# V of the dilated stages projected straight into token rows by a strided stationary operand, in place of projecting it transposed and turning it back on TensorE

## The chip, the cores and the metric

One NeuronCore of a Trainium2 chip runs the whole layer. The metric is the device time of one execution in microseconds (us), the median of the runs shown.

## The reference, cut to what matters

The layer has 1024 channels, one sequence of 512 tokens, and weights in float32. From the normed input `h` (512 x 1024) one wide matrix makes q, k and v of 24 window heads (three groups of 8, dilations 1, 4, 16), q, k and v of 8 differential heads, and gates. What the change touches is how v of the window groups with dilation 4 and 16 is made and laid out.

```python
proj = h @ w_in
qa, ka, va, za, qd, kd, vd, zd, gm = jnp.split(proj, points, axis=-1)
...
for g, (win, dil) in enumerate(zip(DSW_WINDOWS, DSW_DILATIONS)):   # (128,512,2048), (1,4,16)
    o_g, lse_g = dilated_window_attention(qa[:, :, sl], ka[:, :, sl], va[:, :, sl], win, dil)
...
def dilated_window_attention(q, k, v, window, dilation):
    # query at position p attends keys p + m*dilation, |m| <= window/(2*dilation)
    ...
    s = jnp.einsum('bnishe,bnjshe->bnshij', qb, kw) * (Dh ** -0.5)
    p = jnp.exp(s - m)
    o = jnp.einsum('bnshij,bnjshe->bnishe', p / den, vw)
```

## The kernel before, in words

**Numbers.** Every float32 operand of a product is cut in two parts that sum to it, hi (rounded to fp32r) and lo (the rest), and each product is three matmuls: hi·hi, hi·lo, lo·hi (`PASSES`, line 484).

**The plan.** `plan()` (line 83) lists blocks of 256 output columns, each of which is cut in tiles, and gives every tile its ticks. A tick is 12 matmuls with 512 moving columns or 24 with 256. There are ten stages: stages 0 and 1 are the window group of dilation 1, stages 2 and 3 that of dilation 4, 4 and 5 that of dilation 16 (`group_of`, line 56), and 6 to 9 are the differential heads. A stage computes its blocks q, k and v and, woven between these products, the attention steps of the stage before it: scores at one tick, the transposition of the probabilities (`trans`) at the next, probabilities times v (`pv`) one later. Each engine walks over the same ticks in a loop of its own and meets the others by semaphores.

**A q or k tile** is 128 output columns of the projection by all 512 tokens: the stationary operand is a 128x128 piece of the weights, the moving one is `h_hi` or `h_lo` with 512 columns; 8 k-slices by 3 passes are 24 matmuls over 2 ticks. ScalarE copies it out (`rope_copy`), four DMAs swap half heads, GpSimd and VectorE rotate it (lines 689, 1059, 1065), and the result is put in class order for stages 2 to 5 by a strided write of VectorE: tokens with the same position mod 4 stand together (`in_order`, line 455).

**A `v` tile** (stages 0, 1, 6 to 9) is 128 tokens by 256 output columns: the stationary operand is a piece of `h`, the moving one 256 columns of the weights; 24 matmuls in one tick, four tiles to a block (lines 1444 to 1447). ScalarE writes its hi part (line 833), VectorE its lo part (line 1079), straight from the PSUM bank.

**A `vt` tile** (stages 2 to 5) is computed like a q tile: 128 columns of v by 512 tokens, transposed, 24 matmuls of 512 columns in two ticks, two tiles to a block. ScalarE copies it into class order in `head_sums` (line 827), TensorE turns four 128x128 squares of it in the PSUM bank `turned` (`vt_turn`, line 1406), ScalarE and VectorE write hi and lo of v (lines 883 and 1136). The turn of tile j is put at the tick given by `vt_at` (line 165), at the end of that tick, behind its projection products. The bank `turned` is shared with all other transpositions, and their order is numbered in `turned_no` (lines 190 to 201).

**PSUM.** Projection tiles rotate over four banks: tile u waits until tile u-4 has left its bank (`bank_free`, line 1414). The two vt tiles and the four v tiles of a block take the same four ticks, so nothing else in the plan moves.

**The other engines around it.** SyncE queues the loads of weights (`load_half`) and the swaps; ScalarE and GpSimd cut each half block of weights (lines 775 and 665); VectorE takes maxima, rotations and the lo parts. All of them work beside TensorE.

The few lines of the product loop that matter:

```python
if tile.kind == "v":
    dst = proj[:, tile.u % 4, 0:BW]
    left = (h_hi, h_lo)[a][:, k, tile.j * P:(tile.j + 1) * P]
    right = w[b][:, k % 4, :]
else:
    dst = proj[:, tile.u % 4, :]
    left = w[a][:, k % 4, tile.j * P:(tile.j + 1) * P]
    ...
    right = (h_hi, h_lo)[b][:, k, :]
```

Of the kernel before, what the change touches and what calls it, by code (L numbers as in the profile page):

```python
# [20 lines left out]
ACT = mybir.ActivationFunctionType  # L21
# [6 lines left out]
P = 128  # L28
# [27 lines left out]
def group_of(stage):  # L56

    return stage // 2 if stage < N_WIN else 3
# [24 lines left out]
def plan():  # L83

    blocks, stage_block = [], []
    for n in range(N_WIN):
        c = n * BW
        stage_block.append(len(blocks))
        blocks += [Block("q", n, "in", QA + c, KT), Block("k", n, "in", KA + c, KT),
                   Block("vt" if group_of(n) else "v", n, "in", VA + c, KT)]  # L90
    for n in range(N_WIN, STAGES):
# [43 lines left out]
def build(nc, x, c, positions, w_ada, b_ada, norm_pre, w_in, lambda_q1, lambda_k1, lambda_q2,  # L135
# [28 lines left out]
    mix_turn_at = by_tick(range(NT), lambda tt: free_turn(mix_tick[tt] + 4))  # L164
    vt_at = by_tick([t for t in tiles if t.kind == "vt"], lambda t: free_turn(t.last + (1 if t.j else 2)))
    G_TICK = 14
# [24 lines left out]
    for t in range(LAST_TICK + 1):  # L191
        for s in trans_at(t):
            turned_no["step", s.s] = len(turned_no)
        for s in y_at(t):
            turned_no["y", s.hd] = len(turned_no)
        for tt in mix_turn_at(t):
            turned_no["ya", tt] = len(turned_no)
        for i in gate_row_at(t):
            turned_no["gate", i] = len(turned_no)
        for tile in vt_at(t):  # L200
            turned_no["vt", tile.u] = len(turned_no)

# [5 lines left out]
    v_no = ordinals("v")  # L208
    vt_no = ordinals(("vt",))
    vt_tiles = [t for t in tiles if t.kind == "vt"]  # L210
    tanh_no = ordinals(("zd", "za", "ga", "gb"))
# [37 lines left out]
    v_of = {t.which: v_no[t.u] for t in tiles if t.kind == "v"}  # L249
    vt_of = {t.which: t.u for t in tiles if t.kind == "vt"}  # L250

# [3 lines left out]
    with ExitStack() as ctx:  # L255
# [139 lines left out]
        v_hi_done = sem("v_hi_done")  # L395
        vt_copied = sem("vt_copied")
        vt_hi_done = sem("vt_hi_done")
        tanh_done = sem("tanh_done")
# [68 lines left out]

        def vt_parts(half, tile):

            return stage_mem(tile.which)["v"][:, :, half, tile.j * P:(tile.j + 1) * P]  # L470

# [281 lines left out]
        def _(act):  # L753
# [60 lines left out]
            def leave_bank(tile):  # L814
# [7 lines left out]
                act.wait_ge(proj_done, tile.u + 1)  # L822
                if tile.kind == "vt":
                    n = vt_no[tile.u]
                    if n >= 2:
                        act.wait_ge(t_filled, turned_no["vt", vt_tiles[n - 2].u] + 1)
                    nc.scalar.activation(head_sums[:, tile.j, :].rearrange("p (c i) -> p c i", c=4),
                                         bank.rearrange("p (i c) -> p c i", c=4), ACT.Copy).then_inc(vt_copied, 1)
                elif tile.kind == "v":
                    if tile.which >= 2:  # L830
# [46 lines left out]

            def vt_hi(tile):

                if tile.which >= 2:  # L880
                    act.wait_ge(pv_done, last_step[tile.which - 2] + 1)
                act.wait_ge(t_filled, turned_no["vt", tile.u] + 1)
                nc.scalar.activation(vt_parts(0, tile), turned[:].rearrange("p (c e) -> p c e", c=4),
                                     ACT.Copy).then_inc(vt_hi_done, 1)

            def head_squares(s):
# [21 lines left out]
            for t in range(8, LAST_TICK + 1):  # L908
# [11 lines left out]
                for s in trans_at(t):  # L920
                    turned_hi(s)
                for tile in vt_at(t):
                    vt_hi(tile)
                for tt in mix_at(t):
# [37 lines left out]
        def _(dve):  # L962
# [170 lines left out]

            def vt_lo(tile):
                dve.wait_ge(vt_hi_done, vt_no[tile.u] + 1)
                tt_(vt_parts(1, tile), turned[:].rearrange("p (c e) -> p c e", c=4), vt_parts(0, tile).bitcast(F32),
                    ALU.subtract).then_inc(t_read, 1)

            def copy_sums(s):
# [69 lines left out]
            for t in range(8, LAST_TICK + 1):  # L1209
# [27 lines left out]
                for s in pv_at(t):  # L1237
                    if s.last or s.group == 3:
                        copy_sums(s)
                    if s.last and s.group == 3:  # L1240
                        peak(s)
                for tile in vt_at(t):
                    vt_lo(tile)
                for s in y_at(t):
# [49 lines left out]
        def _(pe):  # L1294
# [61 lines left out]
            def pv(s):  # L1356
                pe.wait_ge(t_read, turned_no["step", s.s] + 1)
                if s.head == 0 and s.part == 0:
                    if s.stage in v_of:
                        pe.wait_ge(v_lo_done, v_of[s.stage] + 1)  # L1360
                    else:
                        pe.wait_ge(t_read, turned_no["vt", vt_of[s.stage]] + 1)
                if COPIED_BEFORE[s.s] and (s.group == 3 or s.part == 0):
# [37 lines left out]

            def vt_turn(tile):
                turn_bank(("vt", tile.u))
                pe.wait_ge(vt_copied, vt_no[tile.u] + 1)
                for m in range(NT):
                    ins = nc.tensor.transpose(turned[:, m * P:(m + 1) * P], head_sums[:, tile.j, m * P:(m + 1) * P], ident[:])
                ins.then_inc(t_filled, 1)

            def gate_sum(i):
# [4 lines left out]
            def bank_free(u):  # L1414

                if u < 4:
                    return
                old = tiles[u - 4]
                if old.kind in "qk":
                    pe.wait_ge(rope_copied, rope_no[old.u] + 1)  # L1420
                elif old.kind == "v":
                    pe.wait_ge(v_lo_done, v_no[old.u] + 1)
                elif old.kind == "vt":
                    pe.wait_ge(vt_copied, vt_no[old.u] + 1)
                elif old.kind in ("zd", "za"):
                    pe.wait_ge(z_done, z_no[old.u] + 1)
                elif old.kind in ("ga", "gb"):
                    pe.wait_ge(tanh_done, tanh_no[old.u] + 1)
                else:
                    pe.wait_ge(ab_mixed, MIXED[old.u])  # L1430

            def products(tile, ks):

                nk = tile.block.nk
                for k in ks:
# [7 lines left out]
                    for n, (a, b) in enumerate(PASSES):  # L1443
                        if tile.kind == "v":
                            dst = proj[:, tile.u % 4, 0:BW]
                            left = (h_hi, h_lo)[a][:, k, tile.j * P:(tile.j + 1) * P]
                            right = w[b][:, k % 4, :]
                        else:
                            dst = proj[:, tile.u % 4, :]
                            left = w[a][:, k % 4, tile.j * P:(tile.j + 1) * P]  # L1450
                            if tile.kind == "a":
                                right = ya[b][:, k, :]
                            elif tile.kind == "b":
                                right = yd_at(b, k)
                            else:
                                right = (h_hi, h_lo)[b][:, k, :]
                        ins = mm(dst, left, right, start=k == 0 and n == 0, stop=k == nk - 1 and n == 2)  # L1457
# [46 lines left out]
            for t in range(8, LAST_TICK + 1):  # L1504
# [15 lines left out]
                for i in gate_row_at(t):  # L1520
                    gate_sum(i)
                for tile in vt_at(t):
                    vt_turn(tile)

# [48 lines left out]
```

## Time and profile before

| | us |
|---|---|
| median of 3 runs | 971.97 |
| lowest, highest | 971.89, 977.81 |
| the profiled execution | 971.97 |
| its span in the trace | 970.1 |

The profiled execution took as long as the median. Its span, from the first to the last instruction, is 1.9 us less than its time. In the rows, PE is TensorE's matmul, PEld its weight load, which overlaps with it, DVE is VectorE, ACT ScalarE, POOL GpSimd. L1457 is line 1457, the projection product.

### The profile page before, as it was taken

The page shows a single profiled execution, that of the slowest core. Times are in us where ns is not written, and L with a number is a line of the kernel's source. Part 1 is how long each engine was busy: PE and PEld are TensorE (multiplying, and loading weights), DVE is VectorE, ACT ScalarE, POOL GpSimd, SP SyncE. Part 2 cuts the span into 40 slices and gives each one's busy share as a digit, 9 for nine tenths or more (in the row PEclk, how much of TensorE's full clock was granted, in tenths as well). Part 3 has the DMA queues.
Part 4 walks back from the last instruction along what each step waited for, and adds up shares of the span by engine and source line. Part 5 has one row for each costly group of instructions (what it writes and reads, how often), then busy time and mean ns, then how long its engine had stood idle before and what let it go on. Part 6 is the DMA issues. An engine that isn't in the chain of part 4 may idle for free.

```text
span 970.1 us, 12421 instructions
## 1 busy us (share of the span) xinstructions
PE 844.4 (87%) x4622; PEld 700.0 (72%) x4622; DVE 545.8 (56%) x881; ACT 358.0 (37%) x777; POOL 418.0 (43%) x309
## 2 busy tenths in 40 slices
PE   1588799999999999998878878887888898999897
PEld 1467588888888788886666657666766676888697
DVE  2877496664646464235777777767767664202222
ACT  3333353444353434333234334334425533322411
POOL 2465233433535353246655634133525415544910
PEclk9979799999999999999898989999989998999999
DMA  9763462222333332324322322112211203223512
GB/s 249 194 180 88 169 197 91 76 77 86 90 110 88 106 90 88 112 81 148 98 68 74 99 67 66 44 55 68 68 49 44 66 22 109 87 87 110 172 59 73
DMA packets 89715, 94.76 MB, mean 98 GB/s; under 512 B 5133, under 2 KB 80950, under 8 KB 89526
## 3 DMA queue, kind: packets, MB, share of 16 engines
q1 hardware_dynamic: 89360, 93.54, 31.6%
q0 software_dynamic: 240, 0.39, 0.4%
q8 instruction: 37, 0.61, 0.3%
q14 instruction: 24, 0.20, 0.1%
q10 hardware_dynamic: 54, 0.02, 0.0%
HBM read 78.11 MB, written 5.34 MB: 86 GB/s over the span
## 4 chain that ended last, share of the span: by engine, by line
PE 32%; DVE 28%; issue 11%; ACT 10%; POOL 7%; DMA 6%; SPq 4%; ACTq 0%; DVEq 0%; POOLq 0%
PE proj L1457 22%; DVE rope_o L1065 4%; PE proj L1540 3%; DVE dstat L1105 3%; ACT probs L858 3%; PE score L1336 2%; DVE dstat L1106 2%; DMA rope_s<-rope_x 2%; POOL w_lo L665 2%; SPq L546 2%; DVE probs L1123 2%; POOL rope_x L689 2%; DMA ada<-in_w_ada 2%; ACT at_hi L876 2%; DVE ada_sum L995 2%
## 5 line engine op out<-in xcount | busy, mean ns | idle before, releaser
L665 POOL TENSOR_TENSOR w_lo<-raw,w_hi 128x1024 fp32r<-128x1024 f32 x102 | 248.3, 2439 | 311.5 <-ACT w_hi L775 311.3
L1457 PE MATMUL proj<-h_hi,w_hi 128*128 128x512 f32 x608 | 257.6, 424 | 9.7 <-POOL h_lo L674 6.3
L1457 PE MATMUL proj<-h_lo,w_hi 128*128 128x512 f32 x608 | 244.9, 403 | 0.0
L1457 PE MATMUL proj<-h_hi,w_lo 128*128 128x512 f32 x608 | 244.0, 401 | 0.0
L1457 PEld LDWEIGHTS proj<-h_hi,w_hi 128*128 128x128 f32 x608 | 118.9, 196 | 48.2 <-issue 11.5
L1457 PEld LDWEIGHTS proj<-h_hi,w_lo 128*128 128x128 f32 x608 | 118.5, 195 | 27.3
L1457 PEld LDWEIGHTS proj<-h_lo,w_hi 128*128 128x128 f32 x608 | 119.3, 196 | 21.4
L775 ACT ACTIVATE w_hi<-raw 128x1024 fp32r<-128x1024 f32 x102 | 106.1, 1055 | 10.0 <-PE proj L1457 7.4
L689 POOL TENSOR_TENSOR rope_x<-rope_x,cos_t 128x512 f32<-128x512 f32 x36 | 55.6, 1544 | 105.4 <-DMA rope_s<-rope_x 105.3
L1353 PE MATMUL turned<-ident,probs 128*128 128x128 f32 x256 | 40.7, 283 | 45.5 <-DVE probs L1125 21.6
L1131 DVE TENSOR_TENSOR at_lo<-turned,at_hi 128x512 fp32r<-128x512 f32 x64 | 44.1, 689 | 62.6 <-ACT at_hi L876 62.2
L1382 PE MATMUL sums<-v,at_hi 128*128 128x128 f32 (+1 forms) x256 | 62.3, 313 | 16.2 <-DVE at_lo L1131 16.0
L1353 PEld LDWEIGHTS turned<-ident,probs 128*128 128x128 f32 x256 | 30.3, 143 | 59.8 <-issue 26.4
L858 ACT ACTIVATE probs<-score,dstat 128x512 f32<-128x512 f32 x64 | 43.5, 684 | 76.1 <-DVE dstat L1106 76.1
L866 ACT ACTIVATE probs<-score,rows_out 128x128 f32<-128x128 f32 (+1 forms) x96 | 37.6, 401 | 85.7 <-DVE rows_out L1115 85.7
L1382 PEld LDWEIGHTS sums<-v,at_hi 128*128 128x128 f32 x256 | 48.5, 190 | 23.0 <-DVE at_lo L1131 21.2
L1065 DVE TENSOR_TENSOR rope_o<-rope_x,rope_s 128x512 f32<-128x512 f32 (+2 forms) x38 | 51.7, 1365 | 15.7 <-POOL rope_x L689 14.8
L1384 PE MATMUL sums<-v,at_lo 128*128 128x64 f32 (+1 forms) x256 | 57.8, 234 | 0.0
L1457 PE MATMUL proj<-w_hi,h_hi 128*128 128x256 f32 x160 | 48.6, 304 | 1.9 <-ACT rope_x L804 1.9
L1384 PEld LDWEIGHTS sums<-v,at_lo 128*128 128x128 f32 x256 | 48.9, 191 | 1.3
L876 ACT ACTIVATE at_hi<-turned 128x512 fp32r<-128x512 f32 x64 | 38.0, 594 | 26.7 <-PE turned L1353 26.7
L1457 PE MATMUL proj<-w_lo,h_hi 128*128 128x256 f32 x160 | 46.9, 293 | 0.0
(236 smaller groups left out, 1611.6 us busy)
## 6 DMA issues: line engine op xcount, KB each, us to landing
raw<-in_w_in SPq DMA_DIRECT2D x88, 512.0 KB, 3.5
rope_s<-rope_x SPq DMA_DIRECT2D x144, 64.0 KB, 2.0
ada<-in_w_ada SPq DMA_DIRECT2D x16, 512.0 KB, 6.4
zd<-in_w_ada SPq DMA_DIRECT2D x8, 512.0 KB, 4.8
raw<-in_w_proj_b SPq DMA_DIRECT2D x8, 512.0 KB, 3.4
raw<-in_w_out SPq DMA_DIRECT2D x8, 512.0 KB, 3.4
rows_in<-window_rows SPq DMA_DIRECT2D x4, 792.0 KB, 4.5
window_rows<-rows_out SPq DMA_DIRECT2D x4, 528.0 KB, 3.4
```

What stands on the lines that cost most here:

```text
L665: nc.gpsimd.tensor_tensor(lo, raw[:, n % RAW, :, :], hi.bitcast(F32), ALU.subtract).then_inc(w_lo_done, 1)
L689: nc.gpsimd.tensor_tensor(at, at, cos_t[:], ALU.mult).then_inc(rope_cos_done, 1)
L775: nc.scalar.activation(w_place(half)[0], raw[:, n % RAW, :, :], ACT.Copy).then_inc(w_hi_done, 1)
L858: ins = nc.scalar.activation(probs[:, s.s % 2, i, :], score[:, i, :], ACT.Exp, bias=dstat[:, s.s % 2, i:i + 1], scale=SCALE, accum_out=dst ...
L866: ins = nc.scalar.activation(probs[:, s.s % 2, 0, i * w:(i + 1) * w], score[:, s.s % 2, i * w:(i + 1) * w], ACT.Exp, bias=rows_out[:, qt, ...
L876: nc.scalar.activation(at_hi[:, s.s % 2, :], turned[:], ACT.Copy).then_inc(t_hi_done, 1)
L1065: ins = tt_(dst, view(at), view(other), ALU.add)
L1131: tt_(at_lo[:, s.s % 2, :], turned[:], at_hi[:, s.s % 2, :].bitcast(F32), ALU.subtract).then_inc(t_read, 1)
L1353: ins = nc.tensor.transpose(turned[:, m * P:(m + 1) * P], probs[:, s.s % 2, 0, m * P:(m + 1) * P], ident[:])
L1382: mm(sums[:, to:to + 2 * width].rearrange("p (w e) -> p w e", w=2), hi[:, col:col + P], v[:, kt, :, col0:col0 + width], start=first, stop= ...
L1384: ins = mm(sums[:, to:to + width], lo[:, col:col + P], v[:, kt, 0, col0:col0 + width], start=False, stop=last, skip_group_check=True)
L1457: ins = mm(dst, left, right, start=k == 0 and n == 0, stop=k == nk - 1 and n == 2)
```

## The change

In stages 2 to 5 the two `vt` tiles of a block become four `v` tiles. So that token rows come out in class order, the stationary operand takes every fourth token of `h`: tile tt is the class tt, its 128 elements in each partition stand 4 elements (16 bytes) apart. All of the `vt` path goes: the copy into `head_sums`, the eight transpositions of a block on TensorE, their places in `turned_no`, the two writes from `turned`. The first pv of such a stage now waits for the lo part of the last v tile. The ticks and all that is done with v afterwards stay.

```diff
@@ plan
-        blocks += [Block("q", n, "in", QA + c, KT), Block("k", n, "in", KA + c, KT),
-                   Block("vt" if group_of(n) else "v", n, "in", VA + c, KT)]
+        blocks += [Block("q", n, "in", QA + c, KT), Block("k", n, "in", KA + c, KT), Block("v", n, "in", VA + c, KT)]
@@ build
-    vt_at = by_tick([t for t in tiles if t.kind == "vt"], lambda t: free_turn(t.last + (1 if t.j else 2)))
...
-        for tile in vt_at(t):
-            turned_no["vt", tile.u] = len(turned_no)
...
-        def vt_parts(half, tile):
+        def v_tokens(h, k, stage, tt):
 
-            return stage_mem(tile.which)["v"][:, :, half, tile.j * P:(tile.j + 1) * P]
+            g = group_of(stage)
+            if g in (1, 2):
+                return h[:, k, :].rearrange("p (i c) -> p c i", c=4)[:, tt, :]
+            return h[:, k, tt * P:(tt + 1) * P]
@@ scalar, leave_bank
-                if tile.kind == "vt":
-                    n = vt_no[tile.u]
-                    if n >= 2:
-                        act.wait_ge(t_filled, turned_no["vt", vt_tiles[n - 2].u] + 1)
-                    nc.scalar.activation(head_sums[:, tile.j, :].rearrange("p (c i) -> p c i", c=4),
-                                         bank.rearrange("p (i c) -> p c i", c=4), ACT.Copy).then_inc(vt_copied, 1)
-                elif tile.kind == "v":
+                if tile.kind == "v":
@@ scalar
-            def vt_hi(tile):
-
-                if tile.which >= 2:
-                    act.wait_ge(pv_done, last_step[tile.which - 2] + 1)
-                act.wait_ge(t_filled, turned_no["vt", tile.u] + 1)
-                nc.scalar.activation(vt_parts(0, tile), turned[:].rearrange("p (c e) -> p c e", c=4),
-                                     ACT.Copy).then_inc(vt_hi_done, 1)
@@ vector
-            def vt_lo(tile):
-                dve.wait_ge(vt_hi_done, vt_no[tile.u] + 1)
-                tt_(vt_parts(1, tile), turned[:].rearrange("p (c e) -> p c e", c=4), vt_parts(0, tile).bitcast(F32),
-                    ALU.subtract).then_inc(t_read, 1)
@@ tensor
-                    if s.stage in v_of:
-                        pe.wait_ge(v_lo_done, v_of[s.stage] + 1)
-                    else:
-                        pe.wait_ge(t_read, turned_no["vt", vt_of[s.stage]] + 1)
+                    pe.wait_ge(v_lo_done, v_of[s.stage] + 1)
...
-            def vt_turn(tile):
-                turn_bank(("vt", tile.u))
-                pe.wait_ge(vt_copied, vt_no[tile.u] + 1)
-                for m in range(NT):
-                    ins = nc.tensor.transpose(turned[:, m * P:(m + 1) * P], head_sums[:, tile.j, m * P:(m + 1) * P], ident[:])
-                ins.then_inc(t_filled, 1)
...
-                elif old.kind == "vt":
-                    pe.wait_ge(vt_copied, vt_no[old.u] + 1)
...
-                            left = (h_hi, h_lo)[a][:, k, tile.j * P:(tile.j + 1) * P]
+                            left = v_tokens((h_hi, h_lo)[a], k, tile.which, tile.j)
...
-                for tile in vt_at(t):
-                    vt_turn(tile)
```

## Rows read from the trace of the kernel before

**Rows 1.** The page: span, busy time of each engine, and PE and its clock in 40 slices.
```profile
span 970.1 us, 12421 instructions
PE 844.4 (87%) x4622; PEld 700.0 (72%) x4622; DVE 545.8 (56%) x881; ACT 358.0 (37%) x777; POOL 418.0 (43%) x309
## 2 busy tenths in 40 slices
PE   1588799999999999998878878887888898999897
PEclk9979799999999999999898989999989998999999
```

**Rows 2.** Windows over the four turned V stages: length, then busy us (and count) per engine.
```profile
core 0: us, PE busy (x) PEld busy (x) DVE busy (x) ACT busy (x) POOL busy (x), PEclk, DMA share, GB/s
205.00:254.90 49.90, 49.43 (x285) 41.76 (x285) 28.54 (x32) 19.79 (x56) 20.39 (x10) 1.00 0.32 94
254.90:303.10 48.20, 47.30 (x267) 39.67 (x266) 25.30 (x30) 20.33 (x54) 21.66 (x11) 1.00 0.33 99
303.10:352.20 49.10, 47.14 (x266) 39.51 (x265) 25.29 (x30) 20.32 (x54) 21.45 (x11) 1.00 0.32 98
352.20:400.00 47.80, 47.05 (x267) 39.74 (x266) 21.70 (x29) 20.00 (x54) 16.65 (x8) 1.00 0.26 83
sum 195.00, PE 190.92 PEld 160.68 DVE 100.84 ACT 80.44 POOL 80.16; mean PE 47.73 PEld 40.17 DVE 25.21 ACT 20.11 POOL 20.04
```

**Rows 3.** Waits of PE, 205 to 400 us: total us, times, longest.
```profile
engine line waited for: us in total, times, longest us
PE turned L1406 <- ACT head_sums L827: 2.3, 3, 0.8
PE sums L1382 <- DVE at_lo L1131: 1.7, 2, 1.2
```

**Rows 4.** Windows of line 1457 alone: 48 products of 512 columns, then 72 of 256.
```profile
412.40:423.25 10.85, 10.85 (x49) 9.00 (x48) 1.00 0.29 89
423.25:431.90 8.65, 8.65 (x73) 8.58 (x71) 1.00 0.32 92
```

**Rows 5.** The chain of waits: start us, us, what; one V^T transposition and its neighbours.
```profile
222.67 2.96 PE proj L1457 x12
225.63 0.44 PE turned L1406 x4
226.07 2.76 PE proj L1457 x12
```

**Rows 6.** Timeline of PE around the first V^T transposition of stage 3: start us, us, what.
```profile
267.08 0.39 PE L1457 MATMUL proj<-h_hi,w_lo 128*128 128x512 f32 x1
268.26 0.63 PE L1406 MATMUL turned<-ident,head_sums 128*128 128x128 f32 x4 [0.79 <-ACT head_sums L827]
268.72 0.39 PE L1325 MATMUL score<-mask_near,ident_b 128*128 128x128 bf16 x4
```

**Rows 7.** Groups of instructions, 205 to 400 us: busy us, mean ns, idle before, releaser.
```profile
L1406 PE MATMUL turned<-ident,head_sums 128*128 128x128 f32 x32 | 4.9, 274 | 2.3 <-ACT head_sums L827 2.3
L827 ACT ACTIVATE head_sums<-proj 128x512 f32<-128x512 f32 x8 | 4.4, 586 | 4.7 <-PE proj L1457 4.7
L883 ACT ACTIVATE v<-turned 128x512 fp32r<-128x512 f32 x8 | 4.8, 603 | 1.1 <-PE turned L1406 1.1
L1136 DVE TENSOR_TENSOR v<-turned,v 128x512 fp32r<-128x512 f32 x8 | 5.5, 692 | 15.3 <-ACT v L883 15.3
```

**Rows 8.** Lines 833 and 1079, whole run: the copy and the cut of a V tile, ns min/median/max.
```profile
L833 ACT ACTIVATE v<-proj x24: 365/378/386, 92.8 to 695.6; 128x256 fp32r<-128x256 f32 x24
...
L1079 DVE TENSOR_TENSOR v<-proj,v x24: 409/418/425, 93.2 to 697.4; 128x256 fp32r<-128x256 f32 x24
```

**Rows 9.** Timeline of the weight loads, contiguous, in front of short products of stage 1.
```profile
208.15 0.19 PEld L1382 LDWEIGHTS sums<-v,at_hi 128*128 128x128 f32 x1
208.26 0.19 PEld L1384 LDWEIGHTS sums<-v,at_lo 128*128 128x128 f32 x1
208.37 0.19 PEld L1382 LDWEIGHTS sums<-v,at_hi 128*128 128x128 f32 x1
208.49 0.19 PEld L1384 LDWEIGHTS sums<-v,at_lo 128*128 128x128 f32 x1
208.60 0.19 PEld L1382 LDWEIGHTS sums<-v,at_hi 128*128 128x128 f32 x1
```

**Rows 10.** Line 1065, 205 to 400 us (strided write), then 400 to 800 us (contiguous): ns min/median/max.
```profile
L1065 DVE TENSOR_TENSOR rope_o<-rope_x,rope_s x13: 1085/1097/3211, 213.1 to 361.0; 128x512 f32<-128x512 f32 x13
...
L1065 DVE TENSOR_TENSOR rope_o<-rope_x,rope_s x16: 691/692/2801, 414.3 to 687.8; 128x512 f32<-128x512 f32 x16
```

**Rows 11.** Timeline: last product of the k tiles of stage 4, and the copy of its bank.
```profile
302.03 0.39 PE L1457 MATMUL proj<-h_hi,w_lo 128*128 128x512 f32 x1
...
305.40 0.58 ACT L804 ACTIVATE rope_x<-proj 128x512 f32<-128x512 f32 x1
```

**Rows 12.** Weight loads at the half clock (timeline), then windows there and at 432 us.
```profile
64.13 0.33 PEld L1457 LDWEIGHTS proj<-h_lo,w_hi 128*128 128x128 f32 x1
64.56 0.33 PEld L1457 LDWEIGHTS proj<-h_hi,w_lo 128*128 128x128 f32 x1
...
59.00:62.00 3.00, 1.01 (x4) 0.86 (x5) 2.93 (x7) 0.00 (x0) 1.87 (x3) 1.00 1.12 321
62.00:65.00 3.00, 3.00 (x9) 2.30 (x8) 3.00 (x8) 2.31 (x3) 1.18 (x1) 0.51 0.99 312
...
432.00:440.00 8.00, 6.06 (x32) 5.74 (x32) 2.74 (x5) 3.28 (x5) 4.51 (x3) 0.79 0.32 87
```

More of the change, by code:

```diff
@@ L208, in build @@
     v_no = ordinals("v")
-    vt_no = ordinals(("vt",))
-    vt_tiles = [t for t in tiles if t.kind == "vt"]
     tanh_no = ordinals(("zd", "za", "ga", "gb"))
@@ L249, in build @@
     v_of = {t.which: v_no[t.u] for t in tiles if t.kind == "v"}
-    vt_of = {t.which: t.u for t in tiles if t.kind == "vt"}
     weights = {"in": w_in[0], "pa": w_proj_a[0], "pb": w_proj_b[0], "out": w_out[0]}
@@ L395, in build @@
         v_hi_done = sem("v_hi_done")
-        vt_copied = sem("vt_copied")
-        vt_hi_done = sem("vt_hi_done")
         tanh_done = sem("tanh_done")
@@ L921, in _ @@
                     turned_hi(s)
-                for tile in vt_at(t):
-                    vt_hi(tile)
                 for tt in mix_at(t):
@@ L1241, in _ @@
                         peak(s)
-                for tile in vt_at(t):
-                    vt_lo(tile)
                 for s in y_at(t):
@@ L1521, in _ @@
                     gate_sum(i)
-                for tile in vt_at(t):
-                    vt_turn(tile)
             for tt in range(NT):
```

## The prediction

> **What bounds the kernel now.** I read the page first. TensorE is busy 87% of the span and no other engine over 56%; in slices 9 to 16 (194 to 388 us), where the four stages with a turned V lie, its digit is 9 or 8 and its clock is full [rows 1]. The windows stage by stage sharpen this: of 195.0 us TensorE is busy 190.9, its weight loads 160.7, VectorE 100.8, ScalarE 80.4 [rows 2]. The waits of TensorE in the same stretch are two small ones, 2.3 us for the copies of V^T in `head_sums` and 1.7 us for the lo part of turned probabilities [rows 3]. So here the time is the pace at which TensorE gets through its own queue. What the change does to that queue counts almost one for one; what it does to other engines counts only if it makes TensorE wait.
>
> What decides is therefore the pitch, the time from one product to the next. Two windows of line 1457 alone, with nothing mixed in, give it: 48 products of 512 columns take 10.85 us, 0.226 us each; 72 products of 256 columns, the present `v` form with contiguous weights, take 8.65 us, 0.120 us each [rows 4]. The stationary operand has a pace of its own: in front of products of 128 and 64 columns its loads start 0.11 us apart whatever follows them [rows 9]. A 256-column product at 0.120 us thus stands only 0.01 us above the pace of its weight load. A 512-column product could hide a load of twice that time, a 256-column one hides none of it.
>
> **The change part by part.** Stages 2 to 5, four blocks.
>
> *Turning goes.* Eight groups of four transpositions, 0.44 us a group in the chain [rows 5], 32 instructions [rows 7]: -3.5 us. Three of the groups stood waiting for the copy; between the end of the last product (267.08 + 0.23) and the first transposition (268.26) lie 0.95 us [rows 6], of which the wait is 0.8 [rows 3]: three times, -2.9 us. What is late next there is nothing on TensorE: scores of the next stage follow at once [rows 6], and their operands were there before the transposition. Together -6.4 us.
>
> *Products double in number and halve in width.* 2 x 24 x 4 = 192 products at 0.226 = 43.4 us become 4 x 24 x 4 = 384. At the contiguous pitch of 0.120 they would take 46.1, +2.7 us.
>
> *The strided weight load.* Each of the 384 loads takes 128 elements that stand 16 bytes apart. No load of the kernel before is strided, so I bound it. Lower end: it costs what a contiguous one does, pitch 0.120. The nearest row for a strided access of SBUF is VectorE's line 1065: the same 512-element addition takes 1.097 us where its write is strided (stages 2 to 5) and 0.692 where it is contiguous (medians; the long ones run beside GpSimd) [rows 10]. That is 0.40 us on 512 elements, 0.79 ns an element; on 128 elements 0.10 us, on top of 0.11: 0.21 us a load. If the access takes simply twice its turns, the load is 0.22. Upper end: the whole 1.097 us by element, 2.14 ns, makes 0.27 us. I can't exclude the lower end, for the row is a write, of another engine, in steps of 512 bytes, at a slower rate of elements than a read by TensorE may have in hand. I take 0.215, because the one strided row pays, and because a load's 0.11 us for 128 elements (0.86 ns each) is a faster rate of lines than VectorE's strided write manages (2.14 ns at most). Then 384 x 0.215 = 82.6 us against 43.4: +39.2 us. None of it is covered: what the loads could hide behind is the product of 0.12.
>
> The Trainium skill speaks to this twice, and not with one voice. "Advanced Engine Details and Errata", section "SBUF Cachelines", says that SBUF has lines of 16 bytes, that two hits on one are needed to absorb the access latency, and that a new line at every access is penalised: with fp32 in steps of 16 bytes every access is a new line, so this rule speaks against the change, and VectorE's row agrees with it in kind. "SBUF — State Buffer", section "Door 1: The DMA port swizzle (why `[64,N]` ≈ `[32,N]`)", counts a step of 4 fp32 as still free; by that sentence alone the sum would be the lower end, 968.
>
> *ScalarE and VectorE.* Per block ScalarE loses 2 x 0.586 + 2 x 0.603 [rows 7] and gets 4 x 0.378 [rows 8], in all -3.5 us; VectorE loses 2 x 0.692 and gets 4 x 0.418, in all +1.2 us. Both are near half busy here [rows 2], beside TensorE: nothing on the path. Uncovered it would be those 1.2 us.
>
> *Banks.* With four tiles, the fourth v tile takes the bank of the last k tile, which ScalarE must have copied. Now that copy starts 3.4 us after the tile's last product (302.03 to 305.40) [rows 11]; three v tiles come first, 3 x 24 x 0.120 = 8.6 us even at the fast pitch. Covered, 0. The same holds for the next q tiles, which now wait for the lo cut of v tiles four tiles back. The first pv now waits for the fourth tile's lo part, two ticks after the v block; hidden. If this cover failed, it would cost what stood beyond the 8.6 us, some 1 us a block. No DMA changes.
>
> *Sum.* -6.4 + 39.2 = +32.8 us on the profiled execution's 971.97, which is also the median: 1004.8, say 1005.
>
> **The rivals.**
>
> *Free stride: the other sign.* TensorE reads 128 strided elements in its 0.11 us. Then -6.4 + 2.7 = -3.7 us: 968.3. It rests on one thing, the pitch in the v tiles of stages 2 to 5; the whole change breaks even at a pitch of (43.4 + 6.4) / 384 = 0.130 us, a mere 0.010 above the contiguous one, and TensorE is the slower above it. For it: streaming moving operands at 512 columns in 0.226 us, TensorE reads an element in 0.44 ns [rows 4], half the 0.86 ns of a weight load, so its way to SBUF has room. Against it: that stream is contiguous, and the only strided row pays 58% more time.
>
> *The penalty is a ratio.* If the strided load stretches as VectorE's instruction does as a whole, by 1.097 / 0.692 = 1.59 [rows 10], 0.11 becomes 0.174: 66.8 - 43.4 - 6.4 = +17.0, 989.
>
> *The clock falls.* Where TensorE had idled, the granted clock fell: 0.51 in 62 to 65 us, after it had been busy for 1.0 of 3 us, and 0.79 in 432 to 440, with 1.9 us idle; at the low level (1.2 GHz) a contiguous load takes 0.33 us and not 0.19 [rows 9, 12]. If an array that waits for its weights fared like an idle one, and all v tiles ran at that level, the pitch of 0.215 would double to 0.43: +82.6 more, 1087. Against it: in 195 us of these stages the clock never fell [rows 2], and TensorE's queue would still never be empty.
>
> *A wait takes the gain.* The bank of the fourth v tile, or ScalarE's queue in front of the v copies: some 1 us a block on top of either case above, 972 with a free stride.
>
> **How the numbers follow.** Forecast (pitch 0.19 to 0.24, with 0.27 as its far end): 0.58, own range 995 (384 x 0.19 = 73.0) to 1014 (0.24: 92.2), likeliest 1005; the far end, 103.7 - 43.4 - 6.4 = +53.9, is 1026. Ratio, 989: 0.08. Free stride, 968, with or without the small wait: 0.29. Clock, 1087: 0.03. What I have not thought of: 0.02. A measurement of this kernel tells about 1%, 9.7 us, from no change. Slower by more than that (a pitch over 0.155) are the forecast, the ratio and the clock, with half of the unthought: 0.70. Within 1% lies the free stride: 0.28. Faster by more than 1% would need over twice the saving that I can count: 0.02. The range must take in the free stride, or 3 in 10 would be left out: 966 to 1018. It leaves out the clock and the far end of the pitch.
>
> **What would show it.** In the changed profile: (1) a window over the v tiles of stages 3 to 5, line of the projection alone, has 96 products a block, and its length by their number is the pitch: 0.215 by the forecast, 0.120 by the rival; the starts of their weight loads show the same, while their durations would grow from 0.19 to some 0.29. (2) The v tiles of stages 0, 1 and 6 to 9 stay at 0.120. (3) The transpositions of V^T and the 2.3 us wait are gone. (4) The q and k ticks keep their 0.226. (5) The granted clock of 205 to 430 us stays 1.00. (6) No new wait of TensorE above 1 us for ScalarE's copy of a k bank. The prediction is wrong if the weight loads of the strided tiles start 0.12 us apart; it is off in size if they start at some other distance, each 0.01 us of pitch being 3.8 us of time.

## The result, and the profile after

The changed kernel takes 1010.4 us (median of 4 runs, 1007.8 to 1016.4); the kernel before, run beside it, 974.9 (971.9 to 980.1). The ratio is 1.0387, 95% interval 1.0346 to 1.0430; it rests on all 23 executions on record (median 1013.0, 1007.8 to 1020.1), not on the four alone, whose medians differ by 35.5 us. Slower by 3.9%, or 37.6 us on 971.97. The two profiled spans, 970.1 and 1009.3 us, differ by 39.2.

The page of the changed kernel: span, busy time by engine, then PE and its clock in 40 slices, to be read against [rows 1].

```profile
span 1009.3 us, 12743 instructions
PE 887.9 (88%) x4782; PEld 753.8 (75%) x4782; DVE 546.3 (54%) x889; ACT 355.8 (35%) x777; POOL 416.2 (41%) x309
PE   1688799999999999999887778887888988999897
PEclk9979799999999999999998998999989998999999
```

TensorE's busy time rose from 844.4 to 887.9 us, that of its weight loads from 700.0 to 753.8, and all other engines stayed within 3 us. The windows over the stages with the changed V (columns as in [rows 2]) show where. They run from the first V product of stage 2, at 206.0 us, to the place in the plan that the kernel before reaches at 400 us, so they hold the same stages as [rows 2]:

```profile
206.00:268.20 62.20, 61.37 (x326) 55.81 (x325) 29.28 (x35) 19.53 (x56) 20.90 (x10) 0.97 0.26 76
268.20:325.40 57.20, 57.20 (x307) 52.31 (x305) 25.39 (x32) 19.80 (x54) 20.15 (x10) 1.00 0.28 84
325.40:382.70 57.30, 57.30 (x307) 52.34 (x306) 26.75 (x32) 19.77 (x54) 20.89 (x11) 1.00 0.28 83
382.70:440.00 57.30, 57.30 (x307) 52.44 (x306) 22.09 (x32) 19.48 (x54) 16.46 (x8) 1.00 0.23 70
sum 234.00, PE 233.17 PEld 212.91 DVE 103.51 ACT 78.58 POOL 78.40; mean PE 58.29 PEld 53.23 DVE 25.88 ACT 19.64 POOL 19.60
```

The same work takes 234.0 us instead of 195.0, so 39.0 of the 39.2 us are lost here. They are made up as follows: the products of the projection line are busy 188.3 us instead of 142.5 (+45.8), the transpositions of V^T are gone (-3.5), and TensorE's idle time falls from 4.1 us to 0.8 (-3.3). The weight loads are busy 212.9 us, before 160.7. Windows of the projection line alone: one strided v tile, then contiguous v tiles of stage 6, then its k tiles.

```profile
268.00:273.80 5.80, 5.67 (x24) 5.68 (x24) 1.00 0.19 45
463.10:471.90 8.80, 8.80 (x74) 8.67 (x72) 1.00 0.31 90
452.30:463.10 10.80, 10.80 (x49) 8.93 (x49) 1.00 0.31 92
```

24 strided products take a little under 5.8 us; 74 contiguous ones of the same width take 8.8 us (0.12 each, as in [rows 4]); the 512-column ones are at 0.22 to 0.23 as before. The chain of waits has 48 strided products in a row (start us, us, what):

```profile
280.84 11.29 PE proj L1416 x48
292.12 0.24 PE score L1296 x4
292.36 1.48 PE score L1307 x12
293.85 5.67 PE proj L1416 x24
```

11.29 / 48 = 0.235 us each. Under them the weight loads, by the timeline of that engine part (start us, us, what), start 0.23 to 0.24 us apart and last 0.33 us, where contiguous ones start 0.12 apart and last 0.19:

```profile
286.69 0.33 PEld L1416 LDWEIGHTS proj<-w_hi,h_lo 128*128 128x128 f32 x1
286.93 0.33 PEld L1416 LDWEIGHTS proj<-w_hi,h_hi 128*128 128x128 f32 x1
```

0.33 us is also what a contiguous load takes at the low clock [rows 12]; the duration alone can't tell the two. The granted clock can: it is 1.00 in the windows of 268.00 and 463.10 alike, and the loads there are 0.235 and 0.12 apart. The waits of TensorE in this stretch (total us, times, longest) are down to one, and the wait for `head_sums` is gone:

```profile
engine line waited for: us in total, times, longest us
PE sums L1350 <- DVE at_lo L1109: 0.8, 1, 0.8
```

Behind that one wait the clock fell. Windows of 3 us around it:

```profile
251.00:254.00 3.00, 2.17 (x19) 1.65 (x17) 1.81 (x3) 2.48 (x4) 1.40 (x1) 1.00 0.27 66
254.00:257.00 3.00, 3.00 (x15) 2.59 (x15) 1.71 (x4) 0.57 (x3) 3.00 (x3) 0.63 0.27 68
257.00:260.00 3.00, 3.00 (x12) 2.38 (x12) 2.98 (x1) 0.93 (x6) 2.23 (x1) 0.80 0.37 129
```

TensorE is busy 2.17 of 3 us in 251 to 254, and then the granted clock is 0.63 and 0.80 until 260: some 3.4 us at the low level. The tile k of stage 3 that falls in it takes 10.7 us from first to last product, and 8.3 before; the wait is part of that, and the clock's share is about 1.7 us, by which the projection products of this stage (busy 48.3 us) exceed those of the next three (46.6 to 46.7). The kernel before had no fall between 205 and 400 us [rows 2], though it idled as much or more in 3 us:

```profile
337.00:340.00 3.00, 1.96 (x18) 1.86 (x19) 1.98 (x3) 2.15 (x3) 1.72 (x1) 1.00 0.31 77
```

So the wait came ahead of the fall, but that it alone caused it is not shown.

### The profile page after: what moved, and what is told of

The parts are those of the page before. It is cut to its first block, busy times and chain, and to the rows that moved or that the text cites. A ratio compares the mean times of both kernels' runs of the same rounds, so it can differ in the third digit from the quotient of the medians.

```text
span 1009.3 us, 12743 instructions
## 1 busy us (share of the span) xinstructions
PE 887.9 (88%) x4782; PEld 753.8 (75%) x4782; DVE 546.3 (54%) x889; ACT 355.8 (35%) x777; POOL 416.2 (41%) x309
## 4 chain that ended last, share of the span: by engine, by line
PE 44%; DVE 24%; issue 10%; ACT 9%; POOL 6%; DMA 5%; SPq 3%; ACTq 0%; DVEq 0%; POOLq 0%
PE proj L1416 32%; PE proj L1497 3%; DVE dstat L1083 3%; PE score L1307 3%; ACT probs L846 3%; DVE rope_o L1043 2%; DVE dstat L1084 2%; DMA ada<-in_w_ada 2%; POOL w_lo L659 2%; DVE probs L1101 2%; PE turned L1324 1%; PE sums L1350 1%; DVE ada_sum L973 1%; ACT junk L870 1%; SPq L540 1%
## 5 line engine op out<-in xcount | busy, mean ns | idle before, releaser
L1416 PE MATMUL proj<-h_hi,w_hi 128*128 128x512 f32 x544 | 232.7, 428 | 9.9 <-POOL h_lo L668 5.7
L1416 PE MATMUL proj<-h_lo,w_hi 128*128 128x512 f32 x544 | 220.5, 405 | 0.0
L1416 PE MATMUL proj<-h_hi,w_lo 128*128 128x512 f32 x544 | 219.9, 404 | 0.0
L1416 PEld LDWEIGHTS proj<-h_hi,w_lo 128*128 128x128 f32 x544 | 107.1, 197 | 24.7
L1416 PE MATMUL proj<-w_hi,h_hi 128*128 128x256 f32 x288 | 99.4, 345 | 1.9 <-ACT rope_x L798 1.9
L1416 PE MATMUL proj<-w_lo,h_hi 128*128 128x256 f32 x288 | 96.5, 335 | 0.0
L1416 PE MATMUL proj<-w_hi,h_lo 128*128 128x256 f32 x288 | 96.4, 335 | 0.0
L1324 PE MATMUL turned<-ident,probs 128*128 128x128 f32 x256 | 40.9, 284 | 46.6 <-DVE probs L1103 21.7
L1416 PEld LDWEIGHTS proj<-w_hi,h_hi 128*128 128x128 f32 x288 | 73.1, 254 | 5.3 <-issue 2.8
L1416 PEld LDWEIGHTS proj<-w_lo,h_hi 128*128 128x128 f32 x288 | 73.6, 256 | 0.0
L1416 PEld LDWEIGHTS proj<-w_hi,h_lo 128*128 128x128 f32 x288 | 73.3, 255 | 0.0
L846 ACT ACTIVATE probs<-score,dstat 128x512 f32<-128x512 f32 x64 | 43.4, 684 | 76.7 <-DVE dstat L1084 76.7
```

Of the source, the lines that this page charges most:

```text
L846: ins = nc.scalar.activation(probs[:, s.s % 2, i, :], score[:, i, :], ACT.Exp, bias=dstat[:, s.s % 2, i:i + 1], scale=SCALE, accum_out=dst ...
L1324: ins = nc.tensor.transpose(turned[:, m * P:(m + 1) * P], probs[:, s.s % 2, 0, m * P:(m + 1) * P], ident[:])
```

## The experiments

All kernels below keep the plan, the count of products and their widths, unless the edit says otherwise. A single time is one execution, beside a kernel before that ran from 969 to 984 us; the pitch is read in each trace and doesn't scatter so. Below, the V stretch is the time from the first V product of stage 2 to the end of the same group of transpositions in stage 6, at 403.4 us in the kernel before: the same work in every kernel, read from one profiled execution of each. There were eleven runs.

**Tokens side by side.** Is it the step, or the narrow products?

```diff
 def v_tokens(h, k, stage, tt):
-    return h[:, k, :].rearrange("p (i c) -> p c i", c=4)[:, tt, :]
+    return h[:, k, tt * P:(tt + 1) * P]
```

> The v tiles of stages 2 to 5 take their 128 tokens side by side, as those of stages 0 and 1 do, so the order by class is left out of V; the number and width of all instructions are those of the changed kernel. Theory (the strided weight load sets the pitch): pitch of these tiles back to 0.120 us, time 3 to 4 us under the kernel before, ratio 0.996. Rival (the narrow products or the bank rotation cost the time, not the stride): pitch stays near 0.235 or new waits stay, time near 1010.

The weight loads of these tiles (timeline, start us, us):

```profile
213.88 0.19 PEld L1416 LDWEIGHTS proj<-w_hi,h_lo 128*128 128x128 f32 x1
214.00 0.19 PEld L1416 LDWEIGHTS proj<-w_hi,h_hi 128*128 128x128 f32 x1
```

Pitch 0.120, and the loss is gone: 975.9 us, ratio 0.9984 (0.9952 to 1.0016) to the kernel before, where the changed kernel has 1.0387. The step is the whole cost. The 3.7 us that should have been gained are not seen either, though the interval can't exclude them. The waits of TensorE, 205 to 420 us:

```profile
engine line waited for: us in total, times, longest us
PE score L1296 <- DVE k_lo L1050: 4.9, 3, 2.6
PE sums L1350 <- DVE at_lo L1109: 1.7, 2, 0.9
```

A wait of 4.9 us for `k_lo`, which neither kernel has in this stretch; from 254 to 302 us the granted clock is 0.93. VectorE's timeline shows why it is late:

```profile
264.99 3.22 DVE L1043 TENSOR_TENSOR rope_o<-rope_x,rope_s 128x512 f32<-128x512 f32 x1 [1.24 <-POOL rope_x L683]
269.23 0.42 DVE L1057 TENSOR_TENSOR v<-proj,v 128x256 fp32r<-128x256 f32 x1 [1.03 <-ACT v L821]
269.57 0.68 DVE L1124 TENSOR_REDUCE rows_out<-sums 128x256 f32<-128x512 f32 x1
270.17 0.68 DVE L1050 TENSOR_TENSOR k_lo<-rope_o,k_hi 128x512 fp32r<-128x512 f32 x1
```

The rotation of the last k tile ends at 268.2; then VectorE writes the lo part of a V tile (which had waited for ScalarE's copy of V, queued behind the k copy), and a sum, and only then `k_lo`, done at 270.85. In the kernel before, VectorE's timeline has the rotation end at 266.9 and `k_lo` at 268.35 with no V work between:

```profile
267.66 0.69 DVE L1072 TENSOR_TENSOR k_lo<-rope_o,k_hi 128x512 fp32r<-128x512 f32 x1 [0.26 <-ACT k_hi L812]
```

That is 0.4 us ahead of the scores at 268.72, but 0.09 us behind the start of the V^T transposition at 268.26 and 1.0 us behind the last product (267.31) [rows 6]. It is the same in stages 4 and 5 (0.09 and 0.10 us behind). The wait for `head_sums` thus hid that `k_lo` was late as well: with that wait gone, the scores would by these rows (an estimate) wait some 1 us even without V's copies in the queue.

**The same with `k_lo` moved ahead of V.**

```diff
-rope_lo_at = by_tick([t for t in tiles if t.kind in "qk"], lambda t: rope_tick(t) + 1)
+at_once = lambda t: t.kind == "k" and t.j == 1 and 2 <= t.which <= 5
+rope_lo_at = by_tick([t for t in tiles if t.kind in "qk" and not at_once(t)], lambda t: rope_tick(t) + 1)
...
 for tile in rope_at(t):
     rope_turn(tile)
+    if at_once(tile):
+        rope_cut(tile)
```

> The kernel step1 (tokens side by side, so V without its order by class) with one thing moved: for the second k tile of stages 2 to 5 VectorE writes the lo part right behind the rotation, ahead of the lo part of the V tile that it did first. Theory (in step1 the first scores of a stage wait for k_lo, because V's copy and cut stand ahead of it in the queues of ScalarE and VectorE): the wait of the scores, 4.9 us in 3 places, goes below 2 us, the clock no longer falls after it, and the time comes to 968 to 971, ratio 0.994 to 0.997. Rival (k_lo was late because the rotation itself is, its data coming 1 to 2 us later than the scores): the wait stays above 3 us and the time at 975.

Waits of TensorE from 190 us on:

```profile
engine line waited for: us in total, times, longest us
PE score L1299 <- DVE k_lo L1051: 2.3, 3, 1.4
PE sums L1353 <- DVE at_lo L1110: 2.2, 4, 1.1
```

The wait is half of what it was, 2.3 us, not below 2 and not above 3: both theories hold a part, queue order and a rotation that comes late. The three waits left are 1.4, 0.3 and 0.5 us long. The clock still falls behind them, 0.92 and 0.74 in the windows from 270 to 280 us, which the theory had excluded. The median is 972.8, above the 968 to 971 expected, and the ratio 0.9975 (0.9946 to 1.0005). The interval holds no change as well as the 3.7 us, so the gain of turning less is left open. The V stretch of the kernel before, of step1 and of step1_once:

```profile
205.00:403.40 198.40, 194.32 (x1094) 163.53 (x1094) 102.55 (x124) 81.37 (x218) 82.55 (x38) 1.00 0.30 92
204.20:408.05 203.85, 197.12 (x1254) 174.71 (x1254) 96.41 (x132) 78.26 (x218) 80.88 (x38) 0.97 0.30 90
206.95:405.60 198.65, 194.19 (x1254) 172.18 (x1254) 99.15 (x132) 77.78 (x218) 82.48 (x38) 0.99 0.30 92
```

In these three executions step1 is 5.5 us longer than the kernel before in the stages where 3.7 less were expected: TensorE idles 6.7 us instead of 4.1, and it is busy longer at a clock of 0.97. Moving `k_lo` gives back 5.2 of the 5.5.

**Steps of 2, 3 and 8 elements.** What in the step costs?

```diff
-    return h[:, k, :].rearrange("p (i c) -> p c i", c=4)[:, tt, :]
+    # step 2
+    return h[:, k, 256 * (tt // 2):256 * (tt // 2) + 256].rearrange("p (i c) -> p c i", c=2)[:, tt % 2, :]
+    # step 3
+    return h[:, k, 32 * tt:32 * tt + 384].rearrange("p (i c) -> p c i", c=3)[:, tt % 3, :]
+    # step 8
+    m = k - k % 2
+    return h[:, m:m + 2, :].rearrange("p a s -> p (a s)").rearrange("p (i c) -> p c i", c=8)[:, 4 * (k % 2) + tt, :]
```

> The same with tokens 2 elements (8 bytes) apart, so that V is in another order. Theory A (a penalty only when each element falls in a 16-byte line of its own): two elements a line, loads start 0.120 us apart, time near 968. Theory B (any step over 1 pays): 0.235, near 1010. Theory C (cost grows with the bytes spanned): between, some 0.15 us, near 980.

> Tokens 3 elements (12 bytes) apart, V in another order and with tokens left out: 128 elements lie in 96 or 97 lines of 16 bytes. Theory A with one price per line (0.235 / 128 = 1.84 ns): 96 x 1.84 = 0.177 us, time near 987. A variant of A in which a step under 16 bytes is free: 0.120, near 968. Theory B: 0.235, near 1010.

> Tokens 8 elements (32 bytes) apart, over two k slices, V in another order. Theory A: no more lines than with a step of 4, one for each element, so 0.235 and near 1010. Theory C: the span doubles, so the pitch does too, 0.4 us or more, near 1070.

Weight loads in the v tiles of each (timeline, start us, us): step 2, step 3, step 8.

```profile
213.82 0.20 PEld L1416 LDWEIGHTS proj<-w_lo,h_hi 128*128 128x128 f32 x1
213.94 0.20 PEld L1416 LDWEIGHTS proj<-w_hi,h_lo 128*128 128x128 f32 x1
```

```profile
276.90 0.26 PEld L1416 LDWEIGHTS proj<-w_lo,h_hi 128*128 128x128 f32 x1
277.07 0.26 PEld L1416 LDWEIGHTS proj<-w_hi,h_lo 128*128 128x128 f32 x1
```

```profile
276.81 0.34 PEld L1417 LDWEIGHTS proj<-w_lo,h_hi 128*128 128x128 f32 x1
277.04 0.34 PEld L1417 LDWEIGHTS proj<-w_hi,h_lo 128*128 128x128 f32 x1
```

| step, bytes | pitch, us | load, us | 16-byte lines x 1.84 ns | V stretch, us (before: 198.4) | time, us |
|---|---|---|---|---|---|
| 4 | 0.120 | 0.19 | 0.06 | 203.9 | 975.9 |
| 8 | 0.120 | 0.20 | 0.12 | 202.5 | 981.1 |
| 12 | 0.174 | 0.26 | 0.18 | 215.2 | 992.2 |
| 16 | 0.235 | 0.33 | 0.235 | 237.4 | 1010.4 |
| 32 | 0.240 | 0.34 | 0.235 | 240.7 | 1018.6 |

Theory A, one price for each 16-byte line, was fitted at 16 bytes and gives the pitch at 12 and at 32 within 0.005; that the price stops growing from 16 to 32 bytes is what tells a line of 16. B (0.235 at every step) and C (0.15 at 8 bytes, 0.4 at 32) fall. Up to 8 bytes the price does not show, because contiguous loads have a floor of 0.11 and the product one of 0.12. The last point costs slightly more than the fourth: 384 x 0.005 makes 2 us, the V stretch is 3.3 longer, and the single time is 8 higher; the rest lies outside the changed stages. At 12 bytes and above the V stretch is longer than before by what the prediction's sum makes of the pitch, 384 x pitch - 43.4 - 6.4: +17.0, +40.4 and +42.4 against +16.8, +39.0 and +42.3. At the two fast steps it gives -3.7 against +5.5 and +4.1: there `k_lo` comes too late.

**A strided load under a wide product.** The other half of the argument was that a 256-column product hides nothing.

```diff
 left = w[a][:, k % 4, tile.j * P:(tile.j + 1) * P]
+if tile.kind in "qk" and tile.which in (2, 3, 4, 5):
+    m = k % 4 - k % 2
+    left = w[a][:, m:m + 2, :].rearrange("p k n -> p (k n)").rearrange("p (i c) -> p c i", c=4)[:, 2 * (k % 2) + tile.j, :]
```

> The kernel before, but in the q and k tiles of stages 2 to 5 (384 products of 512 columns) the stationary operand is 128 weights 4 elements (16 bytes) apart, over two k slices, so q and k are projected with the weights in a wrong order. Theory (a weight load is hidden as far as the product before it is long): the load takes 0.235 us against a product of 0.226, so the pitch goes to 0.235 to 0.24, 3 to 5 us in all, time near 976. Rival (a strided load holds up the stream of the product, or is added to it): pitch 0.33 or more, +40 us, near 1012.

```profile
246.16 0.31 PEld L1460 LDWEIGHTS proj<-h_hi,w_hi 128*128 128x128 f32 x1
246.39 0.31 PEld L1460 LDWEIGHTS proj<-h_lo,w_hi 128*128 128x128 f32 x1
```

The loads (timeline, start us, us) last 0.31 us, yet start 0.23 to 0.24 apart: with 384 strided loads under products of 512 columns the one execution takes 978.6 us, which is inside the scatter of the kernel before. The same number under products of 256 columns costs 39. The theory holds by the pitch: a load costs by what sticks out over the product before it.

**The moving operand strided.** Is the price per line one of the memory, or of the weight load?

```diff
 right = (h_hi, h_lo)[b][:, k, :]
+if tile.kind in "qk" and group_of(tile.which) in (1, 2):
+    right = right.rearrange("p (i c) -> p c i", c=4)        # c=2 in moving2
+    dst = dst.rearrange("p (c i) -> p c i", c=4)
+    # moving_pairs: "p (i c e) -> p c i e", c=2, e=2
```

> The kernel before, but in the q and k tiles of stages 2 to 5 (384 products of 512 columns) the moving operand h is read in class order, steps of 4 elements (16 bytes), with contiguous weights; q and k come out in an order that the rotation does not expect. Theory A (one price per 16-byte line for every read of TensorE, 0.235 / 128 = 1.84 ns): 512 lines make 0.94 us a product instead of 0.226, +274 us, near 1245. Theory B (only the weight load pays, the stream does not): pitch 0.226, near 972.

> The same with steps of 2 elements (8 bytes), two elements to a line. Theory A with its price per line: 256 lines make 0.47 us a product, +94 us, near 1066. Theory B: 0.226, near 972. If step 2 is free and step 4 is not, the price is that of a line only where it has one element.

> As moving2, but the moving operand is read in pairs: two neighbouring elements (8 bytes), then a jump over the next two, so every element is still read once and in two sweeps. In moving2 each access was 4 bytes out of 8. Theory (the stream fetches 8 bytes at a time, and a product costs 0.45 us because every fetch holds one wanted element): pairs fill each fetch, pitch back to 0.226, time near 972. Rival (any pattern that is not one contiguous run is streamed at half pace): 0.45, near 1055.

Products (timeline of PE, start us, us) with steps of 4, of 2, and in pairs:

```profile
245.05 0.64 PE L1460 MATMUL proj<-h_hi,w_hi 128*128 128x512 f32 x1
245.51 0.64 PE L1460 MATMUL proj<-h_lo,w_hi 128*128 128x512 f32 x1
```

```profile
244.00 0.64 PE L1460 MATMUL proj<-h_hi,w_hi 128*128 128x512 f32 x1
244.46 0.63 PE L1460 MATMUL proj<-h_lo,w_hi 128*128 128x512 f32 x1
```

```profile
243.90 0.63 PE L1460 MATMUL proj<-h_hi,w_lo 128*128 128x512 f32 x1
244.35 0.64 PE L1460 MATMUL proj<-h_hi,w_hi 128*128 128x512 f32 x1
```

The products start 0.46, 0.45 and 0.45 us apart instead of 0.226, with times of 1061.3, 1054.9 and 1058.0. Both theories fall for the stream. It does pay (so B is wrong), but a step of 4 costs hardly more than one of 2, and with 512 lines in 0.46 us it pays 0.9 ns a line, half of what the weight load pays (so A is wrong). Nor does it help that neighbours are read in pairs. What all three share is half the pace, 0.88 to 0.90 ns an element; what makes the stream fall to it, the step or the short runs, stays open. The destination in PSUM is cut in the same pieces, though it is written in one contiguous sweep; that was not tried by itself.

**Class order made once, read contiguously.** A version with V right that keeps the narrow products: a copy of h in class order in memory that is idle in stages 2 to 5.

```diff
+hc_hi = sb("hc_hi", [P, KT, S], F32R, scope)      # under zd
+hc_lo_a = sb("hc_lo_a", [P, 4, S], F32R, scope)   # under za
+hc_lo_b = sb("hc_lo_b", [P, 4, S], F32R, early)
...
+if HC_TICK <= t < HC_TICK + KT:                   # HC_TICK = 22, on ScalarE
+    nc.scalar.activation(as_class(hc_lo(k)), by_class(h_lo[:, k, :].bitcast(F32)), ACT.Copy).then_inc(hc_lo_done, 1)
...
+if HC_TICK <= t < HC_TICK + KT:                   # on VectorE
+    nc.vector.tensor_copy(as_class(hc_hi[:, k, :]), by_class(h_hi[:, k, :].bitcast(F32))).then_inc(hc_hi_done, 1)
```

> The changed kernel, but the stationary operand of the v tiles of stages 2 to 5 is read contiguously from a copy of h in class order, made once in ticks 22 to 29 by VectorE (8 copies of hi) and ScalarE (8 of lo); V is right. Theory: the pitch is 0.120 and the time that of step1 plus what the copies hold up, 974 to 979, ratio 0.998 to 1.005. Rival (16 strided copies of 512 elements at 1.1 us each stand in the way of the attention steps of stages 1 and 2): 985 or more.

> sorted_h with the lo part of the second k tile right behind its rotation, as in step1_once. Theory: both costs gone, 968 to 972, ratio 0.994 to 0.998: a little faster than the kernel before. Rival (the copies cost what the lost transpositions save): 975, ratio 1.000 or above.

The groups of the copies in the second (out<-in, count, busy us, mean ns), and its waits of TensorE from 190 us on:

```profile
L1244 DVE CAST hc_hi<-h_hi 128x512 fp32r<-128x512 f32 x8 | 6.4, 795 | 0.0
L924 ACT ACTIVATE hc_lo_b<-h_lo 128x512 fp32r<-128x512 f32 x4 | 4.5, 1134 | 0.0
```

```profile
engine line waited for: us in total, times, longest us
PE sums L1380 <- DVE at_lo L1132: 3.2, 3, 1.9
PE score L1326 <- DVE k_lo L1073: 1.2, 2, 0.6
```

sorted_h takes 979.5 us, ratio 1.0050 (1.0024 to 1.0076); with `k_lo` moved, 977.1, ratio 1.0016 (0.9990 to 1.0043). The strided read is out of TensorE's way and 33 and 36 us of the 38 are back; moving `k_lo` takes its wait from 5.0 us to 1.2. But neither is faster than the kernel before. The time is that of the second expectation's rival, 1.000 or above, but its reason, that the copies cost what the lost transpositions save, is not shown. The copies end before 199 us, and the V stretch starts at 203.7 and 205.4 us in the two kernels, against 205.0 before, 204.2 in step1 and 206.9 in step1_once. The loss lies inside the stretch: 202.9 and 200.8 us against 198.4, in the second with 4.4 us of idle TensorE and the clock at 0.97. Why `at_lo` comes up to 1.9 us late there stays open. No version here beats the kernel before by more than its measurement tells.

## Why the prediction was right

The direction and the cause held: slower, by the strided weight load. The time, 1010.4, lies in 966 to 1018 and in the upper part of the likeliest case's own 995 to 1014. The wide range took in no change as well, so the time in it says little; the pitch, which the prediction named as its test, says more. Two terms missed, the size of the pitch and the gain of turning less.

- *What bounds.* TensorE's queue counts one for one: 8.2 us a stage would make +33, and 12.3, 9.0, 8.2 and 9.5 came, 9.8 on average. It stands in the v tiles, whose 384 products went from 0.226 for half as many to 0.235 each.
- *The pitch.* This is the term that was mis-sized: 0.215 taken, 0.235 measured, 384 x 0.020 = 7.7 us. With it the sum is 90.2 - 43.4 - 6.4 = +40.4, against 39.2 between the spans. That closeness is partly luck: the fall of the clock (some 1.7 us) is in the 39.2 and not in the sum, and the projection products grew by 45.8 us with it, where 90.2 - 43.4 makes 46.8 without. Of the ways to it, adding VectorE's surplus (0.10) to the load's own 0.11 was low, and so was doubling (0.22); 0.27 was high: the load pays 1.84 ns for each line. The two levels (hidden at 0.12, paid at 0.235) were told apart rightly by how near the product stood to its load.
- *Turning goes.* The transpositions and their wait are gone, in the changed kernel that is -3.5 us and the 2.3 us of waits for `head_sums`. With fast v tiles it would not have been so. The prediction said of the scores that "their operands were there before the transposition"; they were not. `k_lo` was done at 268.35, after the transposition had started (268.26), 1.0 us after the last product. The 0.95 us that it counted as gained in each of three places were therefore needed by `k_lo` as well. With contiguous tokens V's own copies stood ahead of it in addition, and the scores waited 4.9 us. In the changed kernel the slow v tiles, 5.7 us each, cover that chain; that the sentence did no harm there is luck.
- *The free-stride rival* is refuted at 16 bytes. Its 968.3 had the same flaw: contiguous tokens measured 0.9984 x 971.97 = 970.4, with 968.3 still inside the interval.
- *The ratio rival*, 989 with a pitch of 0.174, is refuted as well; that pitch is what a step of 12 bytes costs.
- *The clock* was to stay at 1.00 from 205 to 430 us. It fell once, for 3.4 us, after the 0.8 us wait and not in the v tiles, and cost some 1.7 us. The rival, a low level in all v tiles, did not occur.
- *Banks, ScalarE, VectorE.* No wait of TensorE for a bank in this stretch; covered, as said.

The prediction had cited two sentences that pull apart. The rows give a pitch of 0.120 us at 8 bytes, 0.174 at 12, 0.235 at 16. For the weight load they agree with the Trainium skill, "Advanced Engine Details and Errata", section "SBUF Cachelines": two hits on a 16-byte line or a penalty. They contradict the Trainium skill, "SBUF — State Buffer", section "Door 1: The DMA port swizzle (why `[64,N]` ≈ `[32,N]`)", by which a step of 4 fp32 is still free. For the moving operand the trace disagrees with the first rule too: two hits a line (8 bytes, 0.45 us) cost as much as one (16 bytes, 0.46), and the contiguous 0.226 was not kept.

## What to carry to other kernels

Before a strided view goes into the stationary operand, set two paces beside each other: the product's (columns) and the load's (lines of 16 bytes that the 128 weights touch, 1.84 ns each here). With 512 columns a strided fp32 load is nearly free, with 256 it doubles the time; the moving operand had no such cover here and halved its pace at each step tried (8 and 16 bytes). And when a piece of work is taken off the bounding engine, look at what else was late behind the wait that you remove: here `k_lo` was done 1.0 us after the last product, hidden by a wait of 0.8 us for another operand.

## What the runs showed of the hardware that was not expected

- A strided weight load is priced by 16-byte line, 1.84 ns, with steps of 12, 16 and 32 bytes at 0.174, 0.235 and 0.240 us.
- The moving stream drops to half its pace, 0.45 us for 512 columns, already at a step of 8 bytes and in pairs of neighbours, and to no less at 16 bytes. Two long runs do not seem to pay: in the kernel before, from 466 us on, a product of 256 columns in two runs of 128 takes 0.17 us and one of 128 columns behind it 0.06.
- The same class-order read of 512 elements, step 16 bytes in SBUF, took VectorE 0.63 us (median; 0.80 on average, with one copy at 1.97) and ScalarE 1.13, where ScalarE's contiguous copy out of SBUF (`k_hi`) takes 0.63. VectorE had paid for the strided write (1.10 against 0.69, [rows 10]), but its strided read takes no longer than the contiguous addition's 0.69; a contiguous copy of VectorE, which would be the fair comparison, was not measured.
- The granted clock fell to the low level for 3.4 us after a stretch of 3 us in which TensorE was idle for 0.8. In the kernel before it stayed at 1.00 after 3 us with 1.0 idle, so what made it fall stays open.
